# Order of the heads in an attention group, the first query load, and the gate diagonal

## The edit

Three things. (1) `UNITS` puts the four differential heads first in each group and the eight MLA heads behind them; steps and positions of the projections follow from it by the same rules. (2) The queries of the first group are loaded by GpSimd at the end of the first block, under a semaphore of their own, when the last tile's `up1` and `uq1` are through and the store of tile 3 has landed; SyncE loads those of the other groups as before. (3) The eight diagonal blocks of the gate are written by VectorE at the start of the second block and not at the step "gate" 0. The text of the first block also stands at another place in the file, unchanged but for the lines below (its carved buffers have to be known).

```diff
-UNITS = (HM, 0, HM + 1, 1, HM + 2, 2, HM + 3, 3, 4, 5, 6, 7)
+UNITS = (HM, HM + 1, HM + 2, HM + 3, 0, 1, 2, 3, 4, 5, 6, 7)
...
                     root(t * 3 + 3, 5)
                     root(t * 3 + 4, 3)
+                pool.wait_ge(ev["up1"], now(NT - 1))
+                pool.wait_ge(ev["uq1"], now(NT - 1))
+                pool.wait_ge(ev["stored"], now(SUPERS[0][0]))
+                for part, t, _, _ in parts_of(0):
+                    pool.dma_start(qTb[0:QK, part].rearrange("p h n -> p (h n)"), q_scr[t, 0:QK]).then_inc(s_qf, 16)
+                    pool.dma_start(dqTb[:, part].rearrange("p h n -> p (h n)"), dq_scr[t]).then_inc(s_qf, 16)
...
-            return sum(32 * len(SUPERS[q]) for q in range(s % 2, s + 1, 2))
+            return sum(32 * len(SUPERS[q]) for q in range(s % 2, s + 1, 2) if q)
...
-                    for part, t, _, _ in parts_of(s):
-                        sp.dma_start(qTb[0:QK, s % 2 * 2 + part].rearrange("p h n -> p (h n)"), q_scr[t, 0:QK]).then_inc(s_q[s % 2], 16)
-                        sp.dma_start(dqTb[:, s % 2 * 2 + part].rearrange("p h n -> p (h n)"), dq_scr[t]).then_inc(s_q[s % 2], 16)
+                    if s:
+                        for part, t, _, _ in parts_of(s):
+                            sp.dma_start(qTb[0:QK, s % 2 * 2 + part].rearrange("p h n -> p (h n)"), q_scr[t, 0:QK]).then_inc(s_q[s % 2], 16)
+                            sp.dma_start(dqTb[:, s % 2 * 2 + part].rearrange("p h n -> p (h n)"), dq_scr[t]).then_inc(s_q[s % 2], 16)
...
-                        if n % 16 == 0:
+                        if n == 0:
+                            pe.wait_ge(s_qf, 32 * len(SUPERS[0]))
+                        elif n % 16 == 0:
                             pe.wait_ge(s_q[i % 2], queries(i))
...
                 v.scalar_tensor_tensor(a2, mods[:, 32:40], 1.0, cols[:, R_G2:R_G2 + KD], ALU.add, ALU.mult).then_inc(s_gt1, 1)
+                for k in range(KD):
+                    v.tensor_scalar(o_sb[:, 1, 0, k * P:(k + 1) * P], ident, mods[:, 16 + k:17 + k], None, ALU.mult).then_inc(s_gt1, 1)
...
                     elif kind == "gate":
-                        if i == 0:
-                            for k in range(KD):
-                                v.tensor_scalar(o_sb[:, 1, 0, k * P:(k + 1) * P], ident, mods[:, 16 + k:17 + k], None,
-                                                ALU.mult).then_inc(s_gt1, 1)
                         v.wait_ge(s_m7, misc_of[kind, i] + 1)
```

More of the change, by code:

```diff
@@ L357, in hybrid_block @@
         junk = carve(arena, dqk_at, QR)[0]
+        at = work
+        wout, at = carve(arena, at, KD, D)
+        pbuf, at = carve(arena, at, 4, D)
+        pT, at = carve(arena, at, 2, KD, P)
+        qTb, at = carve(arena, at, 4, HM, P)
+        dqTb, at = carve(arena, at, 4, HD, P)
+        oT, at = carve(arena, at, KD, P)
+        xb, at = carve(arena, at, 2, D)
+        xh, at = carve(arena, at, D)
+        h2T, at = carve(arena, at, KD, P)
+        wr, at = carve(arena, at, KD, NE)
+        br, at = carve(arena, at, NE)
+        nmax, at = carve(arena, at, 16)
+        sums, at = carve(arena, at, 16)
+        inv, at = carve(arena, at, 8)
+        fac, at = carve(arena, at, 8)
+        st2, at = carve(arena, at, 16)
+        lg, at = carve(arena, at, NE)
+        v8, at = carve(arena, at, 8)
+        i8, at = carve(arena, at, 8)
+        i8f, at = carve(arena, at, TOPK)
+        hot, at = carve(arena, at, TOPK, NE)
+        chosen, at = carve(arena, at, NE)
+        earlier, at = carve(arena, at, NE)
+        slot_f, at = carve(arena, at, NE)
+        w4, at = carve(arena, at, 8)
+        s4f, at = carve(arena, at, TOPK)
+        slots, at = carve(arena, at, 2, TOPK)
+        entry, at = carve(arena, at, 2, TOPK, 2)
+        sq, at = carve(arena, at, HD, P)
+        assert at <= route_at, (at, route_at)
+        o_sb, at = carve(arena, ARENA - 4 * D, 2, 2, D)
+        assert 4 * D <= (NW - in_kv) * SLOT
+        i8 = i8.bitcast(U32)
+        slots = slots.bitcast(I32)
+        entry_i, entry_f = entry.bitcast(I32), entry
+        s_q = [sem("s_q0"), sem("s_q1")]
+        s_qf = sem("s_qf")
         names = ("pKV pQ pDQ pDK pDV tKV tQ up0 up1 uq0 uq1 tDQ tDK tK0 tK1 tN0 tN1 "
@@ L795, in _ @@
                     assert link.done == PER, link.done
[L798 to L833, removed]
         steps = attention_plan()
@@ L837, in hybrid_block @@
         (s_w2, s_scores, s_max, s_exp, s_mixw, s_T, s_ev4, s_ev5, s_pv, s_oev, s_on, s_m7, s_m7ev, s_xh,
-         s_st, s_var2, s_rstd2, s_v2, s_top, s_ew, s_chosen, s_slot, s_cnt) = map(sem, (
+         s_st, s_var2, s_rstd2, s_v2, s_top, s_ew, s_chosen, s_slot) = map(sem, (
              "s_w2 s_scores s_max s_exp s_mixw s_T s_ev4 s_ev5 s_pv s_oev s_on s_m7 s_m7ev s_xh "
-             "s_st s_var2 s_rstd2 s_v2 s_top s_ew s_chosen s_slot s_cnt").split())
-        s_q = [sem("s_q0"), sem("s_q1")]
+             "s_st s_var2 s_rstd2 s_v2 s_top s_ew s_chosen s_slot").split())
         s_x2 = [sem("s_x20"), sem("s_x21")]
```

## What the kernel has to compute

```python
# 8 MLA heads (dqk 96, dv 64), 4 differential heads with two maps each (d 64, dv 128)
p = softmax(where(mask, q k^T * scale, -inf))               # MLA: one map a head
o_mla = p v
w = p1 - lam * p2                                           # differential: two maps a head
o_diff = rms_norm(w v, g_subln, eps=1e-5) * (1 - lambda_init)
x = x + gt1 * (concat(o_mla, o_diff) @ w_out)
```

```python
h = rms_norm(x, g_norm2) * (1 + sc2) + sh2
x = x + gt2 * moe_ffn(h)                                    # top-4 of 32, clamped SwiGLU
return rms_norm(x, g_final)
```

## Where the time went without the edit

| | |
|---|---|
| time, median of 3 runs | 2523.47 us (2522.23 to 2525.08) |
| profiled execution, its own time | 2514.09 us |
| its span in the trace | 2512.3 us |
| PE busy over the span | 2355.2 us (94%) |
| DVE / ACT / POOL busy | 921.3 / 479.5 / 242.5 us |
| PE busy of 12.00 us from 380.00, granted clock | 11.52 us, 1.00 |
| PE busy of 10.30 us from 392.00, granted clock | 0.09 us, 0.62 |
| PE busy of 17.70 us from 402.30, granted clock | 14.21 us, 0.64 |
| PE busy of 20.00 us from 420.00, granted clock | 11.93 us, 0.88 |
| PE busy of 126.00 us from 454.00, granted clock | 113.21 us, 0.93 |
| PE busy of 100.00 us from 580.00, granted clock | 89.65 us, 0.98 |

### Its profile

The page is one execution under the profiler, slowest core; times in us unless marked ns, Lnnn a source line. Parts: engine busy times, 40 slices in busy tenths (PEclk is TensorE's granted clock), DMA queues, the critical chain, the costliest instruction groups (busy, mean ns, idle before and its releaser), DMA issues.

```text
span 2512.3 us, 32543 instructions
## 1 busy us (share of the span) xinstructions
PE 2355.2 (94%) x12232; PEld 1702.0 (68%) x12232; DVE 921.3 (37%) x2479; ACT 479.5 (19%) x1218; POOL 242.5 (10%) x276
## 2 busy tenths in 40 slices
PE   6999996889899869999999999999999999999993
PEld 3555553565665559999999999999954444444441
DVE  4555554674765432222222222222222222222222
ACT  1121212343333111111111111111111111111112
POOL 0000001110110110000100101111010101000001
PEclk9999998899999979999999999999999999999997
DMA  9222224010110078667777788788899999999984
GB/s 363 82 79 74 73 79 136 1 47 35 38 62 26 18 260 297 238 234 245 256 258 255 257 269 280 267 280 289 294 335 355 356 350 362 353 354 352 357 302 150
DMA packets 276419, 547.52 MB, mean 218 GB/s; under 512 B 11518, under 2 KB 45908, under 8 KB 274364
## 3 DMA queue, kind: packets, MB, share of 16 engines
q1 hardware_dynamic: 261888, 507.48, 56.9%
q0 software_dynamic: 13104, 37.64, 6.3%
q10 hardware_dynamic: 1292, 0.57, 0.1%
HBM read 506.48 MB, written 39.17 MB: 217 GB/s over the span
## 4 chain that ended last, share of the span: by engine, by line
PE 62%; DMA 1%; issue 0%; POOL 0%; DVE 0%; SPq 0%; POOLq 0%; DVEq 0%
PE scores L1280 23%; PE scores L1321 16%; PE bank L1298 11%; PE bank L1341 8%; PE scores L1253 2%; PE bank L1264 1%; PE bank L1312 1%; DMA arena<-in_g_final_dram 0%; DMA x_acc<-arena 0%; POOL arena L1112 0%; DVE arena L1742 0%; DMA arena<-x_hat,arena 0%; SPq L1024 0%; POOLq L849 0%; DVEq L948 0%
## 5 line engine op out<-in xcount | busy, mean ns | idle before, releaser
L1280 PE MATMUL scores<-arena 128*128 128x136 f32 (+10 forms) x4352 | 573.9, 293 | 0.0
L1280 PEld LDWEIGHTS scores<-arena 128*128 128x128 f32 x4352 | 570.3, 196 | 0.0
L1321 PE MATMUL scores<-arena 128*128 128x512 f32 x960 | 420.5, 592 | 0.0
L1321 PEld LDWEIGHTS scores<-arena 128*128 128x128 f32 x960 | 179.2, 189 | 215.8 <-issue 215.8
L1298 PE MATMUL bank<-arena 128*128 128x136 f32 (+10 forms) x2176 | 291.4, 292 | 0.0
L1298 PEld LDWEIGHTS bank<-arena 128*128 128x128 f32 x2176 | 285.1, 189 | 0.0
L1341 PE MATMUL bank<-arena 128*128 128x512 f32 x480 | 213.7, 593 | 0.0
L1707 DVE TENSOR_SCALAR arena<-scores,arena 128x136 f32<-128x136 f32 (+10 forms) x136 | 51.2, 376 | 405.0 <-PE scores L1280 405.0
L497 PE MATMUL scores<-arena 128*128 128x512 f32 (+2 forms) x512 | 185.9, 524 | 3.8 <-ACT arena L564 3.8
L1441 ACT ACTIVATE arena<-arena 128x136 f32<-128x136 f32 (+10 forms) x136 | 45.0, 331 | 583.3 <-DVE arena L1707 583.3
L497 PEld LDWEIGHTS scores<-arena 128*128 128x128 f32 x512 | 97.5, 192 | 86.5 <-issue 57.7
(11 more groups left out here) (264 smaller groups left out, 2193.5 us busy)
## 6 DMA issues: line engine op xcount, KB each, us to landing
arena<-in_w_gate_up_dram SPq DMA_DIRECT2D x128, 2048.0 KB, 9.0
arena<-in_w_down_dram SPq DMA_DIRECT2D x64, 2048.0 KB, 9.0
arena<-in_w_ada_dram SPq DMA_DIRECT2D x33, 512.0 KB, 3.8
arena<-in_b_gate_up_dram SPq DMA_DIRECT2D x15, 1024.0 KB, 9.8
arena<-in_x_dram SPq DMA_DIRECT2D x17, 512.0 KB, 3.8
arena<-in_w_ada_dram SPq DMA_DIRECT2D x4, 2048.0 KB, 18.6
arena<-in_b_down_dram SPq DMA_DIRECT2D x15, 512.0 KB, 12.5
arena<-in_w_in_dram SPq DMA_DIRECT2D x3, 2048.0 KB, 21.6
```

The source lines that it names most:

```text
L1280: m = pe.matmul(bank[j % 4][:, half * 256:half * 256 + n], w_slot[j // JP][:, k, lo:lo + 255:2], xT[:, k, 0:n], start=(k == 0), stop=(k == ...
L1321: m = pe.matmul(bank[q][:, :], xT[:, k, 0:P], w_slot[q][:, k, :], start=(k == 0), stop=(k == KD - 1))
```

## Measured

Faster: a run takes 0.69% less time than it did.

The changed kernel takes 2500.6 us (median of 5 runs, 2500.47 to 2503.32), beside 2522.23 us (5 runs, 2514.51 to 2525.08) for the kernel before. The ratio is 0.9931, with a 95% interval of 0.9916 to 0.9947: 0.69% faster, 17.4 us of 2522 (13.4 to 21.2). The two profiled executions differ by less, 2512.3 against 2498.5 us of span, 13.8 us. The kernel before is spread over 10 us from run to run, and its profiled execution was one of the short ones; part of the reason is said at the end. For the same reason the two medians differ by more than the ratio says, 21.6 us.

The account below looks back on a forecast made before the run. TensorE was taken to bound the kernel. Savings of 5 us (query load), 4 us (gate) and 3 us (head order) sum to 12 us, so 2511 us, 0.5% less, with 8 chances in 10 for 2504 to 2518.5 us.

Parts of the forecast that it names:

- that only waits can move: TensorE's computation is unchanged, so only its waits in the attention can move, and what they lose or gain reaches the end.
- counted nothing for the clock: A shorter idle stretch ahead of the first scores may let the granted clock recover sooner; nothing was counted for it.
- the load, 5 us less: Second block's start: with queries loaded in the first block, first scores start at about 397 instead of 402.27 us.
- the 9 forecast: Saved ahead of the head order's effect: 5 us at the first scores and 4 us at the gate product.
- the gate, 4 us less: VectorE writes the eight diagonals during the first scores, so the gate product's 4.15 us wait goes, say 4 us less.
- I put the order at 3 us less: Differential heads first, MLA heads last in each group: no map waits for its mix, but pairs wait for exponentials.
- 18.4 us of waits of today: TensorE's waits in the mixed order: 8.9 us for mixed maps, 5.9 and 3.6 us for exponentials.
- 17 us of new ones: Waits expected to stay at handovers between differential heads in the new order: 3 to 4 us in a group.
- the 3.6 us that the prediction read off as one wait: First group's longest wait of a map for its mix, expected to go with eight MLA heads at the end.
- the later handovers: Next differential pair waits for both exponentials, 2.1 us idle at each of three; projections at second to fourth position fill later ones.
- the prediction's worst case: Projections fill no handovers: 15 cost 2.1 us each, 31 us against 18; with slower turning at half clock, 2529 us.

## Review

### Why the prediction was right in direction and short in size

It forecast 2511 us, 12 us less by its sum, between 2504 and 2518.5 us. By the ratio the kernel lost 17.4 us, which on the 2523.47 us that the forecast started from is 2506 us, inside that range; the median of its own runs is 2500.6 us, 3.4 us below its lower end.

**Right: what bounds the kernel. Wrong: that only waits can move.** The prediction held that TensorE bounds the kernel, that it computes the same, and that what is saved in the attention passes on to the end. The matmul count is the same, and from the last group's first scores to the experts both kernels take 169.3 us, so what is won before is kept. But it also held that only TensorE's waits could move, and counted nothing for the clock. In the first group of heads, 53.20 us before and 42.24 now, 4.62 of the 10.96 us saved are busy time of the same products: behind a wait of 4.15 us the granted clock was 0.66 over 5 us, behind one of 3.60 us it was 0.50 (1.2 GHz), and with these waits the slow stretches went too.

**Right at the start, uncertain at the end: the load, 5 us less.** With their queries loaded early the first scores were expected at about 397 us; they start at 396.82 instead of 402.27 us. How much of that reaches the end is less clear. The early load by itself brought 1.8 us (ratio 0.9993, 0.9982 to 1.0004), and in its one trace the wait for the diagonal blocks was followed by 10 us at a granted clock of 0.50 and 0.58, which took back 2.6 us. On top of the early blocks the load brought 3.3 to 4.1 us.

**Right: the gate, 4 us less.** The product that forms the gate was expected to lose its 4.15 us wait for the diagonal blocks, and it did. Writing the diagonal blocks early, by itself, gave 6.0 us (3.0 to 9.3), and 4.41 us in the first group's trace. Early load and early blocks together gave 10.1 us (6.5 to 13.6) against the 9 forecast. That the sum is so close is partly luck, as the timed values put the load below its 5 us and the gate above its 4, each with a wide interval.

**Mis-sized: "I put the order at 3 us less".** The 3 us were not a full sum: 18.4 us of waits of today less 17 us of new ones are 1.4, the rest stood for waits that had no number, and the 18.4 left out one wait of 1.80 us. With the order changed alone the kernel took 2512.23 instead of 2517.21 us, ratio 0.9974 (0.9963 to 0.9985), 6.5 us less. This is the term that makes 12 into 17 us. Added to the 10.1 us of load and gate it makes 16.6. Two steps in it were off, in opposite directions.

- In the first group the order was worth 7.26 us and not the 3.6 us that the prediction read off as one wait. The wait was seen, but not its cause: VectorE's mix of two maps reads two SBUF operands, and beside GpSimd's eight products with `w_out` it took 1.69 + 2.79 us instead of 0.22 + 0.75. Behind the wait TensorE ran at a granted clock of 0.50 from 440 to 445 us. With those products left out, the old order's first group shrank from 53.20 to 45.20 us, and the order's gain there from 7.26 to 3.27 us. A further 2.1 us is the gate product's wait, which the new order halves by itself (4.15 to 2.04 us) and which the prediction had counted under the early blocks.
- In the later groups the prediction expected that projections would fill the later handovers between differential heads, that 3 to 4 us of waits would stay in a group, 17 us in all, and that a small gain would be left beside them. The third handover of each later group is indeed filled. The first two are not: the four groups behind the first wait 20.3 us for the exponentials (8 waits of 0.3 to 3.6 us), 5.1 each, and all five 24.6 us, between the 17 us expected and the 31 us of the prediction's worst case. The second to fourth groups together take 2.6 us more than before. A handover was put at 2.1 us; it is up to 3.6 us. In the third group of the changed kernel one of 3.37 us has a visible cause, as routing steps of earlier tiles lie between the mix and the next maximum on VectorE:

```profile
532.44 2.00 PE L1174 MATMUL scores<-arena 64*128 64x512 f32 x12 [2.23 <-ACT arena L1393]
...
534.41 0.19 DVE L1631 SCALAR_TENSOR_TENSOR arena<-arena,bank 128x32 f32<-128x32 f32 x1
...
535.51 0.17 DVE L1638 CAST arena<-arena 128x4 int32<-128x4 f32 x1
...
535.82 0.96 DVE L1521 TENSOR_REDUCE arena<-scores 128x1 f32<-128x768 f32 x1
...
540.57 0.78 PE L1174 MATMUL scores<-arena 64*128 64x512 f32 x2 [3.37 <-ACT arena L1393]
```

PE is through with these scores at 534.4 us, but their maximum starts at 535.8 us, since five small routing instructions from 534.41 us on come first. The longest, 3.58 us in the second group, was not taken apart; without GpSimd's products it is 3.56 us in the same place, so they are not its cause.

**The main cause of the measured 17.4 us.** Everything is won before the second group: first scores 5.45 us sooner (no wait for the query load), and a first group of 42.24 instead of 53.20 us (no 4.15 us wait for the gate's diagonal blocks, differential heads whose mixes are done before GpSimd's products begin, and less time at the half clock behind these waits, 4.62 us of busy time). The parts, each timed against the kernel before: early load and early blocks 10.1 us, order alone 6.5 us, sum 16.6, all together 17.4. The largest single mechanism that an experiment isolates in the order's share is the mix beside GpSimd's products: 4.0 of its 7.26 us in the first group, read from one execution of each of the four kernels (either order, with and without those products). In the later groups the two orders are even, or the new one slightly behind: over the groups second to fourth the five profiled kernels in the old order took 289.7 to 296.9 us (mean 293.9), the three in the new order 295.0 to 297.4 (mean 296.5). With that scatter the 2.6 us are not certain. How much of the 5.45 us of the earlier start reaches the end is open, as said above.

### What to carry to other kernels

When an order of work is chosen, look at which VectorE instructions read two SBUF operands, and keep them away in time from long GpSimd instructions (here 2.79 us beside them, 0.75 away from them); those that read PSUM kept their 0.69 us beside them. Look too at what VectorE will next wait for from GpSimd: in the changed kernel it stood idle for 6.75 us behind the same products. Putting heads of one kind together trades one kind of wait for another: here TensorE waited 8.6 us less for mixed maps (8.9 to 0.3) and 14.0 us more for exponentials (11.3 to 25.3), and it paid only in the first group, where a mix had run beside GpSimd and the gate product had waited. A start that is made earlier can lose its gain again: the early load alone measured 1.8 us of its 5, so look at the next wait behind it. And a wait of TensorE is to be priced with the clock behind it, not by its length alone.

### What the runs showed of the hardware

The kernel before took 2512.64 to 2523.44 us in 32 runs on one chip, 10.8 us apart, with the same instructions. The time goes with the mean granted clock of the execution: the four shortest (2512.64 to 2513.25 us) had 0.971, the six longest (2521.55 to 2523.44 us) 0.965 or 0.966. Some of the places can be seen in the traces, one of each kernel: behind the same wait the granted clock falls to 1.2 GHz in one execution and not in another. The old order's second pair of scores in the third group, behind a wait of 1.7 us, took 2.00 us in the kernel before and with the early blocks alone, 2.71 with the early load and blocks, 2.95 with the early load alone and 3.56 without GpSimd's products. The new order's gate product, behind a wait of 2.04 us, took 2.04 us with the order changed alone and 1.13 us without GpSimd's products. Behind the wait of 4.2 us it ran at about half the clock in all three kernels that had it (2.01 to 2.08 us). The clock also fell behind a wait of only 0.28 us: in the third group of the kernel before, a group of projection products took 8.83 us, at a granted clock of 0.81, where its like took 7.09. A wait of 1.7 us thus cost its own length, or that and up to 1.6 us more in the next twelve products alone.

Beside GpSimd's products even the smallest two-operand instruction of VectorE waits: one over 128x1 elements took 1.69 instead of 0.22 us. And so did an instruction with one tensor input: the scaling of 128x4 elements took 1.49 us beside the products in the changed kernel, and 0.17 us in the kernel before, where it fell behind them.
